# First block of a two-block network: output product, layer norm and next features in one stage, and a third weight buffer

**Profile.** How to read it: one execution, slowest core, us unless ns; L and a number is a source line. 1 busy time by engine, 2 the same in 40 slices (tenths; PEclk the granted TensorE clock), 3 DMA queues, 4 the chain that set the end, 5 groups by cost and what they waited for, 6 DMA issues and landing times. The chain is left out here.

```text
span 3928.3 us, 62353 instructions
## 1 busy us (share of the span) xinstructions
PE 3229.3 (82%) x26174; PEld 2615.0 (67%) x26174; DVE 2296.0 (58%) x3991; ACT 1270.8 (32%) x2138; POOL 110.4 (3%) x158
## 2 busy tenths in 40 slices
PE   6669999796699859976773767799999698869998
PEld 5448877554588747754672765688788586657776
DVE  7577766595787564858446445545333646663344
ACT  1223333323333331225332423222233316542233
POOL 0000000000000000100100100000000000000000
PEclk9879999898899979978996998899999899889999
DMA  7234453111133412320001002222212232022231
GB/s 282 97 113 161 169 169 118 49 39 59 63 142 131 121 51 104 104 86 10 13 5 44 5 26 91 81 108 97 86 65 95 77 122 94 1 81 86 86 95 62
DMA packets 58136, 342.36 MB, mean 87 GB/s; under 512 B 8960, under 2 KB 10496, under 8 KB 22144
## 3 DMA queue, kind: packets, MB, share of 16 engines
q1 hardware_dynamic: 55616, 330.73, 23.9%
q0 software_dynamic: 2240, 7.64, 0.6%
HBM read 327.56 MB, written 10.79 MB: 86 GB/s over the span
## 5 line engine op out<-in xcount | busy, mean ns | idle before, releaser
L242 DVE TENSOR_TENSOR weight_lo<-weight_ring,weight_hi 128x1024 fp32r<-128x1024 f32 x361 | 439.4, 1221 | 176.5 <-ACT weight_hi L231 172.0
L231 ACT CAST weight_hi<-weight_ring 128x1024 fp32r<-128x1024 f32 x361 | 375.3, 1043 | 157.2 <-PE banks L368 66.3
L366 PE MATMUL banks<-hT_hi.6,weight_hi 128*128 128x512 f32 (+1 forms) x512 | 175.3, 342 | 12.4 <-DVE weight_lo L242 12.4
L367 PE MATMUL banks<-hT_lo.6,weight_hi 128*128 128x512 f32 (+1 forms) x512 | 174.3, 340 | 0.0
L368 PE MATMUL banks<-hT_hi.6,weight_lo 128*128 128x512 f32 (+1 forms) x512 | 174.2, 340 | 0.0
L267 DVE SCALAR_TENSOR_TENSOR weight_ring<-weight_ring,silu_c2.1 128x256 f32<-128x256 f32 x336 | 161.3, 480 | 0.0
L267 DVE SCALAR_TENSOR_TENSOR side_sum<-weight_ring,silu_c2.1,side_sum 128x256 f32<-128x256 f32 x336 | 161.2, 480 | 0.0
L460 PE MATMUL banks<-weight_hi,left_hi.6 128*128 128x512 f32 x384 | 152.4, 397 | 8.7 <-DVE weight_lo L242 8.7
L366 PE MATMUL banks<-hT_hi.2,weight_hi 128*128 128x512 f32 x352 | 141.8, 403 | 12.7 <-DVE weight_lo L242 12.6
L462 PE MATMUL banks<-weight_hi,left_lo.6 128*128 128x512 f32 x384 | 152.2, 396 | 0.0
L463 PE MATMUL banks<-weight_lo,left_hi.6 128*128 128x512 f32 x384 | 152.0, 396 | 0.0
(11 more groups left out here) (604 smaller groups left out, 8496.3 us busy)
## 6 DMA issues: line engine op xcount, KB each, us to landing
weight_ring<-ff SPq DMA_DIRECT2D x64, 1024.0 KB, 4.8
weight_ring<-ada SPq DMA_DIRECT2D x48, 1024.0 KB, 4.8
weight_ring<-up SPq DMA_DIRECT2D x44, 1024.0 KB, 4.8
weight_ring<-ada_ffn SPq DMA_DIRECT2D x24, 1024.0 KB, 4.9
weight_ring<-down SPq DMA_DIRECT2D x20, 1024.0 KB, 4.8
first_blocks.1<-ada_mix SPq DMA_DIRECT2D x12, 1024.0 KB, 15.9
weight_ring<-ada_mix SPq DMA_DIRECT2D x12, 1024.0 KB, 4.8
weight_ring<-cv_in SPq DMA_DIRECT2D x8, 1024.0 KB, 4.8
```

The source lines that it names most:

```text
L231: self.nc.scalar.copy(hi, raw).then_inc(self.hi_made, 1)
L242: self.nc.vector.tensor_tensor(lo, raw, hi.bitcast(F32), ALU.subtract).then_inc(self.lo_made, 1)
L366: nc.tensor.matmul(out, w_hi, x_hi, start=first, stop=False)
L367: nc.tensor.matmul(out, w_hi, x_lo, start=False, stop=False)
```

**Starting point.**

| what | value |
|---|---|
| profiled execution | 3930.12 us, span of the core 3928.3 us |
| PE busy in the span | 3229.3 us (82%) |
| DVE busy | 2296.0 us (58%) |
| ACT busy | 1270.8 us (32%) |
| GpSimd (POOL) busy | 110.4 us (3%) |
| 670 to 740 us | PE busy 39.87 of 70 us, mean granted clock 0.76 |
| 560 to 670 us | PE busy 109.30 of 110 us, mean granted clock 1.00 |
| 300 to 560 us (first up product) | PE busy 251.27, DVE busy 202.73 of 260 us |
| PE idle before the transposes, then before the next product, passage at 245 to 290 us | 21.7 us, 12.6 us |
| the same, passage at 985 to 1030 us | 21.6 us, 10.7 us |
| one bias addition on POOL (L744) | 3.2 us |
| splitting one weight piece | 1.04 us on ACT (L231), 1.22 us on DVE (L242) |

**Reference program.**

```python
def first_block(x, c, ...):
    for i in range(DEPTH):                       # DEPTH = 2
        shift, scale, gate = _modulation(c, mix_ada_w[i], mix_ada_b[i])
        h = x * (1.0 + scale) + shift
        if i % 2 == 0:
            y = _sgu_pool_mixer(h, ...)          # ends with ... @ ab_w_out
        else:
            y = _conformer_conv(h, ...)          # 31-tap convolution, ends with ... @ cv_w_out
        x = _layer_norm(DEEPNORM_ALPHA * x + (1.0 + gate) * y, mix_ln_g[i], mix_ln_b[i])
        shift, scale, gate = _modulation(c, ffn_ada_w[i], ffn_ada_b[i])
        h = x * (1.0 + scale) + shift
        y = _conv_ffn(h, ...)                    # up, 3-tap convolution, gelu(g) * v, down
        x = _layer_norm(DEEPNORM_ALPHA * x + (1.0 + gate) * y, ffn_ln_g[i], ffn_ln_b[i])
    return x
...
def reference(...):
    x = first_block(...)
    return second_block(x, ...)                  # two layers with RMS norm, attention, a scan, an MLP
```

**Modification.** In three passages (after `ab_out`, `down0`, `cv_out`) one block now holds product, norm and features. The last weight piece of these products goes to a third buffer, and the last two pieces are multiplied tile by tile, so that one tile's sum is complete before the next one's. Each tile is normed at once and transposed without gain and bias. These are folded into the modulation's per-feature coefficients, which ACT and DVE apply, half of the features each. The first weight piece of the next product is split inside this block. The rows' own gain and bias are applied during the next stage, by DVE in the two up products and by POOL in the convolution's stage. The gain and bias are also loaded as columns. In `to_features_stage` ACT now does the modulation of every other feature tile; the second block uses it too. The last passage (after `down1`) keeps the old stage.

```diff
+THIRD_SLOT = ["ab_out", "down0", "cv_out"]
...
+            for p in range(count):
+                third = name in THIRD_SLOT and p == count - 1
+                self.slot.append(PIECES if third else n % PIECES)
+                n += not third
+                self.before.append(held_by.get(self.slot[-1]))
+                held_by[self.slot[-1]] = len(self.slot) - 1
...
+    def hi_early(self, act, host):
+        p = self.first_piece[host]
+        self.early["act"].add(p)
+        i, raw, (hi, _) = self.raw_piece(p)
+        self.arrived(act, i)
+        self.wait_for_slot(act, p)
+        self.nc.scalar.copy(hi, raw).then_inc(self.hi_made, 1)
...
+        if by_tile:
+            held = [weights.take(pe) for _ in range(by_tile)]
+            for e in range(by_tile):
+                side_products(pe, weights.at["pe"] - by_tile + e)
+            for i in range(T):
+                g = g0 + n * T + i
+                for e, (hi, lo) in enumerate(held):
+                    for kk in range(2):
+                        k = k_tiles - 2 * (by_tile - e) + kk
+                        xh, xl = x(p + e, kk, i)
+                        last = three_token_products(ps[g % NROT][:, :], xh, xl, hi[:, kk, :], lo[:, kk, :], k_tiles, k)
+                    if e == by_tile - 1:
+                        last.then_inc(mm_done, 1)
+                    elif i == T - 1:
+                        last.then_inc(weights.piece_used, 1)
+            weights.owed = True
...
+        by_scalar = [f % 2 == 1 for f, _, _ in groups]
...
+                    for g in range(len(groups) + 1):
+                        if g < len(groups) and by_scalar[g]:
+                            f, v, ts = groups[g]
+                            act.wait_ge(mm_done, g + 1)
+                            if g >= 4:
+                                act.wait_ge(lo_made, g - 3)
+                            nc.scalar.activation(place(g)[0], ps[g % NBANK][:, 0:len(ts) * P], ACT.Identity,
+                                                 bias=shift(f, v), scale=scale(f, v)).then_inc(evac_act, 1)
+                        if g >= 1:
+                            x32, hi, _ = place(g - 1)
+                            act.wait_ge(evac_act if by_scalar[g - 1] else evac, so_far(g - 1, by_scalar[g - 1]))
+                            nc.scalar.copy(hi, x32).then_inc(hi_made, 1)
...
-                        if g < len(groups):
+                        if g < len(groups) and not by_scalar[g]:
...
+    def out_product_ln_features_stage(name, x, g_row, b_row, gate, following, hT, affine, first_host):
...
+        PAIR_BANKS = ((1, 2, 3, 4), (5, 6, 0, 1))
+        W = 2 * P
...
+                    sp.dma_start(affine[0][:], rows(g_row)).then_inc(affine_loaded, 16)
+                    sp.dma_start(affine[1][:], rows(b_row)).then_inc(affine_loaded, 16)
+                    for i, row in enumerate((g_row, b_row)):
+                        sp.dma_start(ln_cols[:, i, :], dram[row].rearrange("(f p) -> p f", p=P), allow_slow_non_contiguous=True).then_inc(cols_loaded, 16)
+                    weights.load(sp, name)
+                    sp.wait_ge(affine_loaded, 32)
...
+                    token_products(pe, name, tiles, left, mm_done, evac, by_tile=2)
+                    def turn(tile, fs):
+                        pair = tile // 2
+                        for f in fs:
+                            to = bank_part(pair, f)[:, (tile % 2) * P:(tile % 2 + 1) * P]
+                            last = nc.tensor.transpose(to, resid[:, tiles[tile], f * P:(f + 1) * P], ident[:])
+                            weights.used_by(last)
+                            if tile % 2 and f % 2:
+                                last.then_inc(turned, 1)
+                    pe.wait_ge(centred, 1)
+                    turn(0, range(DK))
+                    pe.wait_ge(centred, 2)
+                    turn(1, range(DK))
+                    pe.wait_ge(evac, 2 * T)
+                    pe.wait_ge(centred, 3)
+                    turn(2, range(DK - 2))
+                    pe.wait_ge(centred, 4)
+                    turn(3, range(DK - 2))
+                    pe.wait_ge(mod_act, 2)
+                    turn(2, range(DK - 2, DK))
+                    turn(3, range(DK - 2, DK))
...
+                    def root(i):
+                        act.wait_ge(var_ready, i + 1)
+                        nc.scalar.activation(inv[:, i:i + 1], mv[:, i, 1:2], ACT.Sqrt, bias=eps[:, 0:1]).then_inc(root_ready, 1)
+                    def centre(i):
+                        act.wait_ge(inv_ready, i + 1)
+                        tile = resid[:, tiles[i], :]
+                        nc.scalar.activation(tile, tile, ACT.Identity, bias=nmean[:, i:i + 1], scale=inv[:, i:i + 1]).then_inc(centred, 1)
+                    def modulate(pair, fs):
+                        for f in fs:
+                            act.wait_ge(turned, 4 * pair + f // 2 + 1)
+                            nc.scalar.activation(place(pair, f, 1), bank_part(pair, f).unsqueeze(1), ACT.Identity,
+                                                 bias=coef[:, 1, f:f + 1], scale=coef[:, 0, f:f + 1]).then_inc(mod_act, 1)
+                    def split(pair, f):
+                        if f < HALF_F:
+                            act.wait_ge(mod_act, pair * HALF_F + f + 2)
+                        else:
+                            act.wait_ge(mod_dve, pair * HALF_F + f + 2 - HALF_F)
+                        nc.scalar.copy(place(pair, f, 2, hT[0]), place(pair, f, 2)).then_inc(hi_made, 1)
+                    for p in range(n_pieces):
+                        weights.hi(act, left.share(p))
+                    weights.hi_early(act, first_host)
+                    act.wait_ge(eps_made, 1)
+                    nc.scalar.activation(warm[:], eps[:], ACT.Sqrt)
+                    for i in range(T):
+                        root(i)
+                        centre(i)
+                    act.wait_ge(coef_made, 1)
+                    modulate(0, range(HALF_F))
+                    for f in range(0, DK, 2):
+                        split(0, f)
+                    modulate(1, range(HALF_F))
+                    for f in range(0, DK, 2):
+                        split(1, f)
+                @block.vector
+                def _(dve):
+                    step = Chain(dve, chained)
+                    def gate_and_add(n, i):
+                        g = n * T + i
+                        t, cols = tiles[i], slice(n * BANK, (n + 1) * BANK)
+                        dve.wait_ge(mm_done, g + 1)
+                        nc.vector.tensor_tensor(gated[:, g % 2, :], ps[g % NROT][:], gate_rows[:, 0, cols], ALU.mult).then_inc(evac, 1)
+                        dve.wait_ge(evac, g + 1)
+                        step(nc.vector.scalar_tensor_tensor(out=resid[:, t, cols], in0=resid[:, t, cols], scalar=ALPHA,
+                                                            in1=gated[:, g % 2, :], op0=ALU.mult, op1=ALU.add))
+                        step(nc.vector.bn_stats(stats[:, i, n, :], resid[:, t, cols]))
+                    def modulate(pair, fs):
+                        for f in fs:
+                            dve.wait_ge(turned, 4 * pair + f // 2 + 1)
+                            nc.vector.tensor_scalar(place(pair, f, 1), bank_part(pair, f).unsqueeze(1), coef[:, 0, f:f + 1], coef[:, 1, f:f + 1],
+                                                    ALU.mult, ALU.add).then_inc(mod_dve, 1)
+                    def split(pair, f):
+                        dve.wait_ge(hi_made, 4 * pair + f // 2 + 1)
+                        nc.vector.tensor_tensor(place(pair, f, 2, hT[1]), place(pair, f, 2), place(pair, f, 2, hT[0]).bitcast(F32), ALU.subtract)
+                    nc.vector.memset(eps[:], LN_EPS).then_inc(eps_made, 1)
+                    for p in range(n_pieces // 2 + 1):
+                        weights.lo(dve, left.share(p))
+                    p += 1
+                    dve.wait_ge(gate_landed, 16)
+                    for i in range(T):
+                        if p < n_pieces:
+                            weights.lo(dve, left.share(p))
+                            p += 1
+                        gate_and_add(0, i)
+                    while p < n_pieces:
+                        weights.lo(dve, left.share(p))
+                        p += 1
+                    weights.lo_early(dve, first_host)
+                    side_sums(dve, name)
+                    dve.wait_ge(cols_loaded, 32)
+                    dve.wait_ge(mods_summed, sums_made[0])
+                    step(nc.vector.tensor_tensor(coef[:, 0, :], ln_cols[:, 0, :], mod[:, DK:2 * DK, 0], ALU.mult))
+                    step(nc.vector.tensor_tensor(coef[:, 1, :], ln_cols[:, 1, :], mod[:, DK:2 * DK, 0], ALU.mult))
+                    nc.vector.tensor_tensor(coef[:, 1, :], coef[:, 1, :], mod[:, 0:DK, 0], ALU.add).then_inc(coef_made, 1)
+                    for i in range(T):
+                        gate_and_add(1, i)
```

(190 more changed lines are left out.)

22 lines of the change are left out of this document (8 added, 14 removed).

**After the run.** Faster: a run takes 1.9% less time than it did.

The kernel after takes 3845.48 us (median of 4 runs, 3843.53 to 3852.19) against 3918.91 us for the kernel before in the same comparison. The ratio is 0.9813 with a 95% interval of 0.9802 to 0.9825: about 73 us faster.

What follows compares the result with a forecast made beforehand. The prediction took PE to be bound by latency in the three passages. Savings of 57 us there, less 12 given back, plus 10 in the feature stages, made 55 us: 3862 us, range 3842 to 3886.

Steps and rivals of the forecast that it cites:

- The passages' limit: Three passages: PE bound by latency, about 36 us from last product to next after the first down product, 17 us remaining.
- perhaps 2 us of arrears: After a passage's last product: DVE's remaining backlog, counted within the 17 us that stay.
- The passages' saving: Three passages: about 19 us saved in each, 57 in all, before about 7 us given back.
- gave back 7 us: Passages: PE must hold both last pieces before the tile order, and DVE has gated sums before their splits; about 7 us.
- The prediction's own total for before: Three passages before the change: about 36 us from last to next product, taken as alike, about 112 us together.
- The missed term: Following stages: added rows' work on DVE, and POOL against DVE in the convolution's stage, costs about 5 us.
- The mis-sized term: Five remaining feature stages: each loses some 2 us since DVE alternates modulations with subtractions and ACT has time; 10 us.
- The forecast's slower ending: Column loads ahead of weights and POOL holding DVE back cost over 25 us each: 3930 us; slower given 0.04.

**Why the prediction was right, and where its sizes were off.**

**The main cause.** The kernel became 73 us faster (ratio 0.9813, 0.9802 to 0.9825) because PE waits less where one product's output is normed and turned into the next product's features. Three such passages, each from the first product of a layer half's last matrix to the first product of the next stage, became 54.7 us shorter by the traces. With the rows' gain and bias put back into the passages alone, they were 30.2 us longer than in the kernel after; with the first weight piece split in the next block again, 11.3 us; with the old order of the last two pieces, 3.4 us; with all three undone, 42.7 us. The 12.0 us that are left belong to the merged block, the folded coefficients, the modulations shared with ACT and the third weight buffer together; no run parts them. The five remaining feature stages (transposes, modulation and split in a stage of their own) gave 15.2 us: with all modulations back on DVE they took their old lengths.

**The passages' limit, as predicted.** The prediction said that PE is bound by latency there, not by products: about 36 us from the last product to the next one after the first down product, of which the change would leave 17. The trace after shows 16.0 us there, and 18.5 and 16.6 us in the other two. The chain that was named is the one that is left: one tile's sum and statistics on DVE, a centring of 1.24 us on ACT, then eight modulations and eight casts on ACT, the last subtraction and the block's start. The forecast allowed DVE perhaps 2 us of arrears before that tile. When the last product starts, DVE is still 1.2 us from the fourth tile after the first down product, 2.3 us in the third passage and 4.2 us in the first, where its four norms of 3.0 us each follow one another without a gap.

**The passages' saving: 50 predicted, 54.7 measured.** The prediction took 19 us for each passage and gave back 7 us because PE must hold both last pieces before the tile order can begin. Those waits were found, 8.6 us in all (3.6, 1.4 and 3.6 us, each for the split of the last piece). In the two passages with 3.6 us they are no net loss: with the old order of the pieces these passages were 0.2 and 0.1 us longer. The saving behind the last product was larger than 57 us, about 64: the two other passages had taken 39 to 40 us from last to first product before, and not 36, and each now takes 16 to 18.5. The prediction's own total for before, 112 us, less three times 17 us gives 61 us; its 57 us came from the shortest passage taken three times.

**The missed term: row work costs nothing in its new place.** The prediction charged about 5 us for the rows' gain and bias in the following stages. The three stages took 749.9 us before and 747.7 us after, and with the row work left out of them 749.4 us; over all the traces their sum lies between 747.1 and 750.3 us, so no cost shows. In the first up stage after the change DVE is busy for 213.26 of 264.30 us while PE is busy for 255.84: there is room for DVE's extra 1.22 us operations. In the convolution's stage the work is on POOL and does slow DVE down, but not PE. Timeline of POOL and then of DVE in the kernel after, from 676 us:

```profile
...
682.59 2.41 POOL L1022 TENSOR_TENSOR residual.1<-residual.1,ln_bias.1 128x1024 f32<-128x1024 f32 x1
684.95 2.41 POOL L1019 TENSOR_TENSOR residual.1<-residual.1,ln_gain.1 128x1024 f32<-128x1024 f32 x1
687.31 3.40 POOL L1022 TENSOR_TENSOR residual.1<-residual.1,ln_bias.1 128x1024 f32<-128x1024 f32 x1
690.66 2.41 POOL L1019 TENSOR_TENSOR residual.1<-residual.1,ln_gain.1 128x1024 f32<-128x1024 f32 x1
...
```

```profile
...
685.13 3.31 DVE L263 TENSOR_TENSOR weight_lo<-weight_ring,weight_hi 128x1024 fp32r<-128x1024 f32 x1 [4.76 <-ACT weight_hi L248]
690.67 3.48 DVE L263 TENSOR_TENSOR weight_lo<-weight_ring,weight_hi 128x1024 fp32r<-128x1024 f32 x1 [2.23 <-ACT weight_hi L248]
...
701.82 1.23 DVE L263 TENSOR_TENSOR weight_lo<-weight_ring,weight_hi 128x1024 fp32r<-128x1024 f32 x1 [4.32 <-ACT weight_hi L248]
...
```

A weight split takes 3.31 and 3.48 us beside POOL and 1.23 us without it; in the kernel with the row work left out, the splits in this place take 1.23 us too. The slow ones are still in time. PE begins pieces at 683.69, 689.26 and 694.85 us, about 5.6 us apart. ACT begins its part of a split when PE has freed a buffer, at 683.97 and 689.51 us, and the two slow splits end at 688.44 and 694.15 us, 0.8 and 0.7 us before PE begins the pieces that they make; PE waits for no split in this stretch. The Trainium skill says on "SBUF — State Buffer", section "SBUF: two separate sides", that a DVE operation with two inputs in SBUF and a GpSimd operation that reads SBUF need one pair of ports, held as an exclusive lock: the operation that starts first holds it for its whole length and the other waits. By that rule these splits would wait for what is left of the POOL operations begun at 684.95 and 690.66 us, 2.2 and 2.4 us; the trace's extra 2.1 and 2.3 us agree.

**The mis-sized term: the feature stages, 10 predicted, 15.2 measured.** The prediction counted some 2 us for each of five stages. That fits the two with 512 tokens (2.3 and 2.2 us). The three with 768 tokens have twice as many groups and gave 3.6, 3.5 and 3.6 us. Before, DVE ran without a gap in them; after, DVE and ACT share the modulations. DVE's timeline in one of them after, then before, over one pair of feature tiles:

```profile
...
1393.76 0.80 DVE L722 TENSOR_SCALAR qk_b.1<-banks,modulation_ada0.1 128x512 f32<-128x512 f32 x1
1394.48 0.68 DVE L727 TENSOR_TENSOR hT_lo.2<-qk_b.1,hT_hi.2 128x512 fp32r<-128x512 f32 x1
1395.08 0.54 DVE L722 TENSOR_SCALAR qk_b.1<-banks,modulation_ada0.1 128x256 f32<-128x256 f32 x1
1395.53 1.35 DVE L727 TENSOR_TENSOR hT_lo.2<-qk_b.1,hT_hi.2 128x256 fp32r<-128x256 f32 x3
1396.80 0.81 DVE L722 TENSOR_SCALAR qk_b.1<-banks,modulation_ada0.1 128x512 f32<-128x512 f32 x1
...
```

```profile
...
1453.79 0.81 DVE L634 TENSOR_SCALAR qk_b.1<-banks,modulation_ada0.1 128x512 f32<-128x512 f32 x1
1454.51 0.69 DVE L639 TENSOR_TENSOR hT_lo.5<-qk_b.1,hT_hi.5 128x512 fp32r<-128x512 f32 x1
1455.11 0.54 DVE L634 TENSOR_SCALAR qk_b.1<-banks,modulation_ada0.1 128x256 f32<-128x256 f32 x1
1455.56 0.42 DVE L639 TENSOR_TENSOR hT_lo.5<-qk_b.1,hT_hi.5 128x256 fp32r<-128x256 f32 x1
...
1458.00 0.81 DVE L634 TENSOR_SCALAR qk_b.1<-banks,modulation_ada0.1 128x512 f32<-128x512 f32 x1
...
```

Two feature tiles take 1396.80 - 1393.76 = 3.04 us after and 1458.00 - 1453.79 = 4.21 us before.

**The sum.** The forecast of 3862 us (range 3842 to 3886) held the measured 3845.48 us, near its lower end. The difference of 17 us is the three terms above: 5 us in the passages, 7 us of row work (5 charged, and 2 by which the three stages came out shorter, no more than their spread between traces), 5 us in the feature stages. The forecast's slower ending, in which the column loads hold up the weights and POOL the convolution's stage by over 25 us each, did not come: from first to last product the three passages' products took 1.0 to 4.9 us longer, mostly by the waits above, and no stage after them became more than 0.9 us longer.

**What to carry to other kernels.**

Where the engine that does the products is idle between two stages, list the chain that it waits for and ask of each link whether the next product needs it. The rows' gain and bias were not needed, because two coefficients per feature replace them, and moving them into a stage where another engine sets the pace was worth more (30 us) than reordering products to finish tiles early (3 us). An operation that becomes slower in its new place costs nothing as long as it still ends before its reader needs the result; read the time between its end and the reader's start before charging for it. A wait in front of the operation is no such reserve, since the operation cannot start earlier.

**What was not expected of the hardware.**

A DVE subtraction of 128x1024 elements that takes 1.23 us took up to 3.48 us beside POOL's row operations, and the stage was no longer for it.

The second block's first mixer, code that the change does not touch, took 901.1 us in the profiled execution of before and 886.1 to 894.9 us in seven others. A difference of two traces can thus hold 10 us and more that no edit made, and stage by stage comparison shows where they lie. Of the 15.0 us between before and after, about 13 lie in two stretches of many small products, from 445 to 589 and from 685 to 880 us behind the mixer's start, where the mean granted clock is the same within 0.01 in both traces (0.99 and 0.99, 0.97 and 0.96); what sets them is open.
